# Value products of a pair of expert tiles taken one pair later in TensorE's order

### What is the reference?

```python
def peer_block(xb, w_q, k1, k2, u_tab, v_tab):
    q = (xb @ w_q).reshape(tb, PEER_HEADS, D_KEY)
    s1 = jnp.einsum("thd,nd->thn", q[..., :half], k1)
    s2 = jnp.einsum("thd,nd->thn", q[..., half:], k2)
    ...   # top 16 of each, top 16 of the sums: eid (8 heads x 16 experts per token), g = softmax
    act = jax.nn.gelu(jnp.einsum("tnd,td->tn", u_tab[eid], xb), approximate=False)
    return jnp.einsum("tn,tnd->td", g * act, v_tab[eid])

def layer(...):
    ...   # front: adaLN, w_in, conv branch, gMLP branch, gates, w_out
    n2 = rmsnorm(x, g_ffn) * (1 + sc2) + sh2
    x = x + gt2 * peer(n2, w_q, k1, k2, u_tab, v_tab)
```

### What was edited?

In TensorE's order the value products of pair `at` are made in the turn of pair `at + 1`, behind its first front step; all the other front steps of a turn come after them. The last pair's products are made behind the loop. The other engines' orders are as before.

```diff
+            def value_before(at):
+
+                if at >= 1:
+                    value(at - 1)
+
-            beside_peer(begin, value, {1: first} | {g.n: front(g) for g in GROUPS[1:]}, lambda at: None, share=0.5)
+            beside_peer(begin, value_before, {1: first} | {g.n: front(g) for g in GROUPS[1:]}, lambda at: None)
+            value(NPAIRS - 1)
```

### What does the profiler show before the change?

How to read it: one execution, slowest core, us unless ns; L and a number is a source line. 1 busy time by engine, 2 the same in 40 slices (tenths; PEclk the granted TensorE clock), 3 DMA queues, 4 the chain that set the end, 5 groups by cost and what they waited for, 6 DMA issues and landing times.

```text
span 3275.9 us, 29351 instructions
## 1 busy us (share of the span) xinstructions
PE 2354.3 (72%) x8956; PEld 940.0 (29%) x8956; DVE 2208.1 (67%) x5442; ACT 994.0 (30%) x2531; POOL 1204.7 (37%) x1072
## 2 busy tenths in 40 slices
PE   7998474978989554886969978756565655686665
PEld 5776141543555110242323534200000000010000
DVE  1535979587468989678755567995767584455554
ACT  1112233243232233334242332323233332223422
POOL 2001333433333344434433343444444344435432
PEclk9999686988999676896989989866666666666656
DMA  8545997988999999999989999999999999999998
GB/s 290 205 167 216 374 379 295 378 357 362 385 403 392 371 369 391 404 420 406 419 352 420 417 421 419 405 373 421 422 421 421 421 422 418 421 391 415 422 423 337
DMA packets 198190, 1239.99 MB, mean 379 GB/s; under 512 B 27952, under 2 KB 27952, under 8 KB 65936
## 3 DMA queue, kind: packets, MB, share of 16 engines
q0 software_dynamic: 149728, 1084.20, 81.0%
q1 hardware_dynamic: 48304, 153.91, 12.3%
HBM read 1229.01 MB, written 9.02 MB: 378 GB/s over the span
## 4 chain that ended last, share of the span: by engine, by line
DMA 36%; PE 31%; DVE 23%; issue 5%; ACT 3%; POOL 2%; SPq 0%; ACTq 0%; DVEq 0%; POOLq 0%
DMA big<-in_experts,eid 19%; PE ps L619 15%; DMA more_rows<-in_experts,eid 11%; PE ps L957 7%; DVE big L1966 5%; PE ps L774 2%; DMA arena<-in_experts,eid 2%; DVE more_rows L1966 2%; DVE arena L1488 2%; POOL big L1329 2%; DVE eid_s L1755 1%; PE ps L675 1%; DMA w<-in_experts,eid 1%; DVE big L1430 1%; DVE eid L1715 1%
## 5 line engine op out<-in xcount | busy, mean ns | idle before, releaser
L1329 POOL DMA_INDIRECT big<-in_experts,eid x710 | 823.4, 1160 | 1497.1 <-PE ps L957 1108.8
L1966 DVE SCALAR_TENSOR_TENSOR big<-big,xr 128x1024 f32<-128x1024 f32 x710 | 855.0, 1222 | 479.4 <-DMA big<-in_experts,eid 459.0
L957 PE MATMUL ps<-big,wd 128*32 128x512 f32 x2840 | 797.8, 797 | 518.7 <-ACT wd L1260 501.7
L1258 ACT ACTIVATE wd<-mask,act 128x32 f32<-128x32 f32 x1024 | 327.7, 320 | 1684.8 <-DVE big L1966 1122.6
L619 PE MATMUL ps<-big,wring 128*128 128x384 f32 (+2 forms) x1584 | 541.9, 493 | 19.5 <-DVE arena L1577 11.1
L957 PEld LDWEIGHTS ps<-big,wd 128*32 128x32 f32 x2840 | 101.0, 121 | 1126.0 <-ACT wd L1260 1025.5
L1329 POOL DMA_INDIRECT more_rows<-in_experts,eid x236 | 269.4, 1141 | 403.1 <-PE ps L957 361.0
L1966 DVE SCALAR_TENSOR_TENSOR more_rows<-more_rows,xr 128x1024 f32<-128x1024 f32 x236 | 284.8, 1222 | 161.5 <-DMA more_rows<-in_experts,eid 158.7
L957 PE MATMUL ps<-more_rows,wd 128*32 128x512 f32 x944 | 266.7, 792 | 160.0 <-ACT wd L1260 158.8
L619 PEld LDWEIGHTS ps<-big,wring 128*128 128x128 f32 x1584 | 299.5, 195 | 278.6 <-issue 89.8
L1260 ACT ACTIVATE wd<-wd,gate 128x32 f32<-128x32 f32 x1024 | 329.1, 321 | 33.1
(11 more groups left out here) (307 smaller groups left out, 2229.7 us busy)
## 6 DMA issues: line engine op xcount, KB each, us to landing
wring<-in_w_in SPq DMA_DIRECT2D x67, 512.0 KB
wring<-in_w_q SPq DMA_DIRECT2D x64, 512.0 KB
big<-in_experts,eid POOLq DMA_INDIRECT x710
wring<-in_w_ada SPq DMA_DIRECT2D x18, 512.0 KB
big<-in_w_ada SPq DMA_DIRECT2D x16, 512.0 KB, 8.2
wring<-in_w_out SPq DMA_DIRECT2D x16, 512.0 KB
xr<-in_w_ada SPq DMA_DIRECT2D x14, 512.0 KB, 4.4
wring<-in_w_v SPq DMA_DIRECT2D x11, 512.0 KB
```

The lines of the kernel that those rows point to most:

```text
L957: mm = mmul(ps[QUAD * j:QUAD * (j + 1), half, :], wd[:, 2 * (at % 4) + jj, :], values[:, at_h], start=(m == 0), stop=(m == HALF - 1))
L1258: ac(wd[:, c + jj, :], mask[:], ACT.Gelu, scale=act[:, c + jj:c + jj + 1]).then_inc(S["gelu"], 1)
L1329: gp.indirect_dma_start(row(r), None, t["experts"], bass.IndirectOffsetOnAxis(ap=index, axis=0)).then_inc(s_row[r], 16)
L1966: v.scalar_tensor_tensor(out=row(r)[:, 0:D], in0=row(r)[:, 0:D], scalar=1.0, in1=x, op0=ALU.mult, op1=ALU.mult, accum_out=act[:, c:c + 1]) ...
```

### What were the times without the change?

| | us |
|---|---|
| time, median of 3 runs (lowest to highest) | 3276.82 (3274.82 to 3279.4) |
| span of the profiled execution | 3275.9 |
| TensorE matmul busy | 2354.3 (72%) |
| VectorE busy | 2208.1 (67%) |
| GpSimd busy | 1204.7 (37%) |
| ScalarE busy | 994.0 (30%) |
| queue of the gathers | 1084.20 MB, 81.0% of 16 engines' span |
| queue of the other loads and stores | 153.91 MB, 12.3% |

### Did it help?

Change in run time: +1.2%.

| | before | after |
|---|---|---|
| time, median of 4 runs (us) | 3278.11 (3274.82 to 3280.29) | 3316.49 (3310.2 to 3319.79) |
| ratio to before | | 1.012, 95% interval 1.0106 to 1.0135 |
| span of the profiled execution | 3275.9 | 3308.1 |
| TensorE matmul busy | 2354.3 | 2333.1 |
| VectorE busy | 2208.1 | 2210.5 |

A forecast was written before the change was run, and what follows sets the result against it. The prediction saw no single engine setting the pace beside the front, and only time DMA does not already fill as gain: 33 us, a third of it expected, about 11 us, with late release priced at nothing. Forecast 3266 us, range 3235 to 3292.

The forecast's parts named there:

- I price this at nothing in the likeliest case: Row-buffer release where TensorE has no slack: value up to half a pair later, about 3 us of 7; likeliest cost nothing.
- A DMA share of 0.93 to 0.99: Beside the front: DMA share 0.93 in 600 to 900 us, 0.99 by 1200 to 1500; only the unfilled part can become time.
- Where TensorE has slack, it reaches the deferred product before its weights do: Value products put off in TensorE's order: where TensorE has slack, the release of row buffers is not later.
- About 11 us: Gain from running front steps while TensorE waits for weights: a third of the smaller bound, 33 us.
- a third of DMA's unused time: Three front stretches lack 0.07, 0.03 and 0.01 of 300 us, or 33 us; a third expected as gain, about 11 us.
- the last stretch: 2400 to 2800 us, only gathers, DMA share 1.01, 421 GB/s; with no front step, some 1,080 us of the run cannot move.
- The strongest way to the other side: Eight buffers already the limit: 1.57 us waits grow by 1 us in some 30 pairs, about 3300 us; slower given 0.28.

### Why was the prediction wrong?

**The cause.** The kernel became 38 us slower (3278.11 to 3316.49 us) because the value products, which hand a pair's two row buffers back to the gathers, now come later, and eight buffers are too few for that. Two measurements show it. Half-size rows fit 16 to the space of eight: with half rows in 8 buffers the change cost 36 us (2772.78 to 2808.5 us), and with the same half rows in 16 buffers 0.6 us (2750.25 to 2750.83 us). And with the products left in their old place and only the signal of release made later, the kernel took 3328.38 us, and 3370.59 us with it still later, beside 3276.31 us. There the next gathers came 3.42 and 5.48 us later on average after a pair's weights were ready, where the change made them 1.87 us later.

**"I price this at nothing in the likeliest case": the step that failed.** The prediction saw that the release would come up to 3 us later, which was not too low (the gathers came 1.87 us later on average), then took it as free because the gather queue was deep. It was not deep enough. Beside the front (the first half of the layer for the next tokens, worked off in steps between the pairs) 4.1 gathers were on their way on average in the kernel before (issued and not yet landed, pairs 0 to 311), and 8.0 of then ten buffers from pair 320 on, where no front step holds the products up. VectorE stood 326 us waiting for rows between 400 and 2260 us before the change (238.7 us for `big`, 86.9 us for `more_rows`), and 383 us after. These waits were a warning in the profile before; the prediction quoted one of them, of 1.57 us, and put no price on it. A DMA share of 0.93 to 0.99 did not rule them out. Nor was a full DMA needed for the loss: with half rows the share was 0.71 from 400 to 2100 us, and the change cost the same.

**"Where TensorE has slack, it reaches the deferred product before its weights do": wrong.** TensorE's slack is often not at the product but at the front step ahead of it. That step belongs to the next pair's turn, and can wait for a VectorE step that stands behind that pair's dot products. For pair 266 the weights were ready at 1992.01 us and the products started at 2004.14, behind a front matmul ahead of which TensorE had stood idle for 8.08 us, waiting for VectorE. Over pairs 0 to 311 TensorE's idle time between weights ready and products rose from 52 to 173 us. With the products at the end of their own turn, and so ahead of the next turn's first step, the loss was 6 us in place of 38: most of it comes with that one step.

**"About 11 us" of gain from running ahead: not there.** TensorE's wait for weights from 400 to 1900 us did fall, from 450.2 to 401.9 us, but no time was gained by it. With half rows and 16 buffers, where nothing is lost by a late release, the change gained nothing either (0.6 us slower). The prediction took a third of DMA's unused time as gain without a chain that leads from TensorE's wait to that time.

**What was right.** From 2400 to 2800 us nothing moved (421 GB/s before and after), and no time was lost after pair 296, as said of the last stretch. The strongest way to the other side was named with its mechanism, buffers as the limit and longer waits for rows, but at about 3300 us: it was 16 us short, and outside of the range that was given.

**What stays open.** How the loss divides between the later release itself and the place of the products. By mean delay (0.74, 0.80, 1.32, 3.42 and 5.48 us gave 0, 6, 8, 52 and 94 us) the change's 1.87 us would cost about 20 us on a straight line; it cost 38. In pairs 200 to 296 a late release alone, 1.97 us more delay, lost 4.3 us, and the change with 2.25 us lost 21.2. The ring in which a late row delays VectorE, VectorE a front step, and that step the products, would feed on itself and fits the trace at pair 266, but no run separates its share. That scarce buffers are needed for all of it is shown, for half rows, by the 16-buffer pair.

### What carries over to other kernels?

Count an instruction that frees a buffer as part of the load's path: the time from a load's issue to the release of its buffer, times the rate of loads, is the number of buffers needed. Here 624 gathers in 1908 us are one each 3.06 us, so eight buffers allow a mean round trip of 24.5 us, and a buffer held longer delays a gather wherever that is used up. Before deferring such an instruction, look at what it is put behind: work of the next turn may wait for an engine that waits for the very rows whose buffers are held. If a deferral is wanted for other reasons, add the buffers first, or put it no further than the end of its own turn (6 us here in place of 38).

### What did the runs show of the hardware?

A semaphore raised by TensorE's sequencer is not a mark of progress of its matmuls. At the same place in the order, the sequencer's signal delayed the next gathers by 1.32 us and cost 8 us, while a signal from the last matmul ahead of that place delayed them by 3.42 us and cost 52 us. The Trainium skill, "PSUM — Partial Sum Buffer", section "Engine vs sequencer instructions", says that semaphore operations run on the sequencer and matmuls in the datapath behind a queue; these two runs agree. So an experiment that moves a signal has to hang it on an instruction of the engine, and its trace has to be read for the delay that it really gave: the two runs with the sequencer's signal looked like a refutation of the buffers' part, and only gave too small a delay.
